# Strassen's seven block products in part of a down projection, on a kernel bound by TensorE

## The edit

In the last six units of rows (units 16 to 21 of 22, that is 12 row blocks, the hidden activations of the last three FFN tiles) the down projection takes two column tiles together. Two row blocks, two token halves and two column tiles make a 2 x 2 by 2 x 2 product of blocks: eight block products, now computed as seven (Strassen's method, in Winograd's form). Six row units in each of two pairs of column tiles make twelve such groups. The four sums of activation blocks are made by VectorE once for each FFN tile (`add_forms`) and split in two parts by ScalarE and VectorE. The four sums of weight blocks are made by VectorE for each group, in place in the ring (`split_seven`): the two loaded units take slots 0 and 1, the sums go into slots 2 and 3, so that a group takes four slots and two loads. The seven products of a pair accumulate in seven banks (four `tb` banks and three `acc` banks), and VectorE adds them together once a pair (`combine`, `combine_first`). The order of the units changes so that plain units lie between the groups. The `x` buffer holds some of the sums meanwhile: `x` is written to device memory at the FFN's start and read back in the second pair. Three loops of two turns become straight code.

```diff
+FORMS = 4
+FORM_TILES = 3
+FORM_UNITS = range((FT - FORM_TILES) * 2, FT * 2)
+def down_order():
+    order = []
+    for pair in range(2):
+        a, b = 2 * pair, 2 * pair + 1
+        plain = lambda t, first, end: [("plain", t, i) for i in range(first, end)]
+        seven = lambda i: [("seven", pair, FORM_UNITS[i])]
+        order += plain(a, 0, 4) + seven(0) + plain(a, 4, 8) + seven(1) + plain(a, 8, 12) + seven(2) + plain(b, 0, 4) + seven(3)
+        order += plain(b, 4, 8) + seven(4)
+        if pair == 0:
+            order += plain(b, 8, 12) + seven(5) + plain(a, 12, 16) + plain(b, 12, 16)
+        else:
+            order += plain(b, 8, 11) + plain(a, 12, 13) + seven(5) + plain(a, 13, 16) + plain(b, 11, 16)
+    return order
...
+            def split_seven():
+                first, wide, second = c.n["raw"], slice(0, UNIT), slice(N, UNIT)
+                a, b, outside, chained = ((first + i) % RING for i in range(4))
+                landed = lambda i: 16 * ((first + i) // RING + 1)
+                unit = c.n["unit"]
+                def remainder(i, at):
+                    dve.wait_ge(hi_ready, unit + i + 1)
+                    return dve.tensor_tensor(lo[:, i, at], raw[:, i, at], hi[:, i, at].bitcast(F32), ALU.subtract)
+                dve.wait_ge(raw_loaded[a], landed(0))
+                dve.wait_ge(raw_loaded[b], landed(1))
+                dve.wait_ge(unit_split, first - 1)
+                dve.tensor_tensor(raw[:, outside, :].rearrange("p (a n) -> p a n", a=2), raw[:, b, :].rearrange("p (a n) -> p a n", a=2),
+                                  raw[:, a:b + 1, 0:N], ALU.subtract).then_inc(raw_loaded[outside], 16)
+                remainder(b, second)
+                dve.wait_ge(raw_loaded[outside], landed(2))
+                dve.wait_ge(unit_split, first)
+                dve.tensor_tensor(raw[:, chained, 0:N], raw[:, b, second], raw[:, outside, 0:N], ALU.subtract).then_inc(sum_written, 1)
+                dve.wait_ge(sum_written, c.up("sum_written"))
+                dve.tensor_tensor(raw[:, chained, second], raw[:, a, second], raw[:, chained, 0:N], ALU.subtract)\
+                    .then_inc(raw_loaded[chained], 16)
+                remainder(a, wide).then_inc(unit_split, 2)
+                remainder(outside, wide).then_inc(unit_split, 1)
+                remainder(chained, wide).then_inc(unit_split, 1)
...
+            def add_forms(i):
+                block = lambda tt, e: blocks_in[:, :, tt * P:(tt + 1) * P].rearrange("p i (j e t) -> p e j i t", j=2, e=2)[:, e]
+                form = lambda f: forms[:, f].rearrange("p j (i t) -> p j i t", i=4)
+                dve.tensor_tensor(form(2), block(0, 0), block(1, 0), ALU.subtract)
+                chain(dve.tensor_tensor(form(0), block(1, 0), block(1, 1), ALU.add))
+                chain(dve.tensor_tensor(form(1), form(0), block(0, 0), ALU.subtract))
+                dve.tensor_tensor(form(3), block(0, 1), form(1), ALU.subtract).then_inc(forms_ready, 1)
...
+            def combine(pair):
+                dve.wait_ge(unit_used, RING + LAST_SEVEN[pair])
+                dve.wait_ge(shared_copied, pair + 1)
+                chain(dve.tensor_tensor(outer[:, 0, :], tb[:, 1, :], shared[:], ALU.add))
+                dve.tensor_tensor(inner[:], tb[:, 2, :], outer[:, 0, :], ALU.add)
+                chain(dve.tensor_tensor(outer[:, 0, :], tb[:, 3, :], outer[:, 0, :], ALU.add))
+                chain(dve.tensor_tensor(outer[:, 1, :], tb[:, 3, :], inner[:], ALU.add))
...
+                dve.tensor_tensor(acc[:, 2:4, :], acc[:, 2:4, :], outer[:], ALU.add).then_inc(sums_added, 1)
...
+            def seven_products(pair, i, first, last):
+                form, j = divmod(i - FORM_UNITS[0], 2)
...
+                for groups in (((tb[:, 0, :], plain(0, 0), 0, first, last), (acc[:, 0, :], plain(1, 0), 1, False, False)),
+                               ((acc[:, 2, :], summed(3), 1, first, last),),
+                               ((tb[:, 3, :], summed(0), 0, first, last), (tb[:, 2, :], summed(2), 1, first, last)),
+                               ((tb[:, 1, :], summed(1), 0, first, last), (acc[:, 1, :], plain(1, 1), 1, False, False))):
+                    s = c.slot("unit", RING)
+                    pe.wait_ge(hi_ready, c.up("unit"))
+                    for dst, (h, l), w, start, _ in groups:
+                        pe.matmul(dst, h, hi[:, s, w * N:(w + 1) * N], start=start, stop=False, skip_group_check=True)
+                        pe.matmul(dst, l, hi[:, s, w * N:(w + 1) * N], start=False, stop=False, skip_group_check=True)
+                    pe.wait_ge(unit_split, c.up("raw"))
+                    for dst, (h, l), w, _, stop in groups:
+                        mm = pe.matmul(dst, h, lo[:, s, w * N:(w + 1) * N], start=False, stop=stop, skip_group_check=True)
+                    mm.then_inc(unit_used, 1)
...
+            act.dma_start(x_rows, x[:]).then_inc(x_moved, 16)
...
+            act.dma_start(x[:], x_rows).then_inc(x_moved, 16)
```

More of the change, by code:

```diff
@@ L122, in spaced @@
     return [first + i * units // n for i in range(n)]
+FORMS = 4
+DOWN0 = FFN0 + FT * 16
+FORM_TILES = 3
[13 more added lines that the diff above has]
+    return order
+DOWN = down_order()
+DOWN_AT, _at = {}, DOWN0
+for _step in DOWN:
+    DOWN_AT[_step] = _at
+    _at += 4 if _step[0] == "seven" else 1
+POOL0 = _at
+SEVEN_AT = [DOWN_AT[step] for step in DOWN if step[0] == "seven"]
+HALVED = [at + 1 for at in SEVEN_AT]
+LAST_SEVEN = [max(DOWN_AT[step] for step in DOWN if step[0] == "seven" and step[1] == pair) + 4 for pair in range(2)]
+FIRST_DONE = [max(DOWN_AT[step] for step in DOWN if step[0] == "plain" and step[1] == 2 * pair) + 1 for pair in range(2)]
+PAIR_DONE = [max(DOWN_AT[step] for step in DOWN if step[0] == "plain" and step[1] == 2 * pair + 1) + 1 for pair in range(2)]
+assert PAIR_DONE[1] == POOL0 and all(at % RING == 0 for at in SEVEN_AT)
 LATE = spaced(GATES0 + 20, 44, 44) + spaced(MERGE0, 32, 30) + spaced(OUT0, 24, 22) + spaced(FFN0 + 8, 128, 32)
@@ L328, in two_blocks @@
         x3q = sb("x3q", [P, 8, T], at=free)
+        forms = sb("forms", [P, FORMS, 2, P], at=tok_at + TT * N * 4)
+        formh, forml = ([sb(f"form{part}{i}", [P, FORMS, 2, P], F32R, at=at) for i, at in enumerate(ats)] for part, ats in (
+            ("h", (x_at, x_at + 8 * KB, h_at + 16 * KB)), ("l", (x_at + 4 * KB, x_at + 12 * KB, h_at + 20 * KB))))
+        outer = sb("outer", [P, 2, N], at=h_at + 4 * KB)
+        inner = sb("inner", [P, N], at=sgt_at)
+        shared = sb("shared", [P, N], at=sgt_at + 2 * KB)
+        x_rows = nc.dram_tensor("x_rows", (P, TT, D), F32, kind="Internal").ap()
         fmix0 = [sb("fmix0a", [P, 2 * N], at=h_at), sb("fmix0b", [P, 2 * N], at=free + 2 * FK * T * 4)]
@@ L387, in two_blocks @@
         unit_used = sem("unit_used")
+        sum_written = sem("sum_written")
+        forms_ready = sem("forms_ready")
+        form_hi = sem("form_hi")
+        form_split = sem("form_split")
+        sums_added = sem("sums_added")
+        first_summed = sem("first_summed")
+        shared_copied = sem("shared_copied")
         acc_free = [sem(f"acc_free{i}") for i in range(4)]
@@ L610, in _ @@
                 load(wa[RING_MODS + unit][:, 0:4 * 80 if unit in NARROW else UNIT])
-            stream(wa, RING_MODS + FFN0, STREAM)
+            at = RING_MODS + FFN0 + 2 * KD + FT * 16
+            stream(wa, RING_MODS + FFN0, at)
+            for kind, _, _ in DOWN:
+                for _ in range(1 if kind == "plain" else 2):
+                    load(wa[at])
+                    at += 1
+                if kind == "seven":
+                    c.up("unit", 2)
+            stream(wa, at, STREAM)
             stream(wb, 0, B_UNITS)
@@ L766, in split @@
                 for _ in range(units):
-                    n = 4 * 80 if c.n.get("unit", 0) in NARROW else n_wide
+                    n = slice(0, 4 * 80 if c.n.get("unit", 0) in NARROW else n_wide)
+                    if c.n.get("unit", 0) in HALVED:
+                        n = slice(N, UNIT)
                     c.up("raw", MODS.get(c.n.get("unit", 0), 0))
@@ L774, in split @@
                     act.wait_ge(unit_used, c.at("unit") + 1)
-                    act.activation(hi[:, s, 0:n], raw[:, r, 0:n], ACT.Copy).then_inc(hi_ready, 1)
+                    act.activation(hi[:, s, n], raw[:, r, n], ACT.Copy).then_inc(hi_ready, 1)
                     c.up("unit")
@@ L1164, in hidden @@
             def hidden(n, turned):
-                split(16)
+                split(FFN0 + 16 * n + 28 - c.n["unit"])
                 hidden_hi(n, turned)
@@ L1172, in _, with round_forms @@
             read_out(lambda tt: sgt[:, tt, :], 0, ACT.Silu)
-            for n in range(FFN_MOD - 1):
+            def round_forms(i):
+                act.wait_ge(forms_ready, i + 1)
+                if i == 0:
+                    act.wait_ge(x_moved, 32)
+                act.activation(formh[i][:], forms[:], ACT.Copy).then_inc(form_hi, 1)
```

(168 more changed lines are left out.)

22 lines of the change are left out of this document (14 added, 8 removed).

## What the kernel has to compute

```python
h2 = rms_norm(x, g_pre_ffn[l]) * (1 + scale_f) + shift_f
f = (jax.nn.silu(h2 @ w_ffn_gate[l]) * (h2 @ w_ffn_up[l])) @ w_ffn_down[l]   # (256 x 5632) @ (5632 x 2048)
x = x + gate_f * rms_norm(f, g_post_ffn[l])
```

## Baseline

| what | before |
| --- | --- |
| time, median of three runs | 2342.95 us |
| lowest and highest | 2342.09, 2345.71 us |
| the profiled execution: its span | 2345.4 us |
| TensorE busy | 2321.1 us (99%) |
| TensorE's share of the chain that ended last | 87% |
| VectorE busy | 1650.9 us (70%) |
| ScalarE busy | 1127.3 us (48%) |
| splitting `lo` on VectorE | 968.9 us, 1209 ns each |
| splitting `hi` on ScalarE | 842.8 us, 1048 ns each |
| HBM read | 534.91 MB, 229 GB/s over the span |

### One profiled run, no edit

The page is one execution under the profiler, slowest core; times in us unless marked ns, Lnnn a source line. Parts: engine busy times, 40 slices in busy tenths (PEclk is TensorE's granted clock), DMA queues, the critical chain, the costliest instruction groups (busy, mean ns, idle before and its releaser), DMA issues.

```text
span 2345.4 us, 31395 instructions
## 1 busy us (share of the span) xinstructions
PE 2321.1 (99%) x10755; PEld 1903.5 (81%) x10755; DVE 1650.9 (70%) x2103; ACT 1127.3 (48%) x1431; POOL 447.3 (19%) x878
## 2 busy tenths in 40 slices
PE   8999999999999999999999999999999999999998
PEld 6877788887878888888888888888888888888887
DVE  5887899999876666655544456676765577888764
ACT  4544545543574444444444455444744444544654
POOL 0001001423002112112100001111121135687310
PEclk9999999999999999999999999999999999999999
DMA  9986469999957777876655657666566666666564
GB/s 392 393 321 203 156 242 371 348 346 340 370 186 252 263 258 237 266 234 196 235 197 190 196 169 232 210 220 216 182 210 216 201 211 202 196 199 192 184 210 155
DMA packets 175644, 562.65 MB, mean 240 GB/s; under 512 B 30464, under 2 KB 34848, under 8 KB 174880
## 3 DMA queue, kind: packets, MB, share of 16 engines
q1 hardware_dynamic: 145584, 528.28, 66.4%
q0 software_dynamic: 27136, 23.91, 3.5%
q10 hardware_dynamic: 2800, 8.81, 1.1%
HBM read 534.91 MB, written 2.11 MB: 229 GB/s over the span
## 4 chain that ended last, share of the span: by engine, by line
PE 87%; DVE 5%; DMA 4%; issue 2%; ACT 1%; POOL 0%; ACTq 0%; SPq 0%; DVEq 0%
PE acc L2543 27%; PE acc L2550 26%; PE acc L2544 26%; DMA raw<-in_wa_dram 2%; DVE lo L1505 2%; DVE macc L1541 1%; PE tb L2628 1%; DMA start_raw<-in_wa_dram 1%; ACT hi L775 1%; PE tb L3163 1%; PE tb L2544 0%; PE tb L2543 0%; PE tb L2550 0%; PE tb L2676 0%; PE acc L2601 0%
## 5 line engine op out<-in xcount | busy, mean ns | idle before, releaser
L1505 DVE TENSOR_TENSOR lo<-raw,hi 128x1024 fp32r<-128x1024 f32 (+1 forms) x808 | 968.9, 1209 | 546.4 <-ACT hi L775 542.5
L775 ACT ACTIVATE hi<-raw 128x1024 fp32r<-128x1024 f32 (+1 forms) x808 | 842.8, 1048 | 969.4 <-PE acc L2550 663.8
L2543 PE MATMUL acc<-hi,Hh 128*128 128x512 f32 x1928 | 757.9, 393 | 2.0 <-DVE v L1796 1.2
L2544 PE MATMUL acc<-hi,Hl 128*128 128x512 f32 x1928 | 751.6, 390 | 0.0
L2550 PE MATMUL acc<-lo,Hh 128*128 128x512 f32 x1928 | 516.2, 390 | 4.0 <-DVE lo L1505 4.0
L2543 PEld LDWEIGHTS acc<-hi,Hh 128*128 128x128 f32 x1928 | 362.6, 188 | 83.3 <-issue 6.3
L2550 PEld LDWEIGHTS acc<-lo,Hh 128*128 128x128 f32 x1928 | 361.9, 188 | 80.3 <-DVE lo L1505 4.8
L2544 PEld LDWEIGHTS acc<-hi,Hl 128*128 128x128 f32 x1928 | 362.6, 188 | 74.0 <-issue 0.2
L2543 PE MATMUL acc<-hi,hbh 128*128 128x512 f32 x512 | 202.7, 396 | 0.0
L2544 PE MATMUL acc<-hi,hbl 128*128 128x512 f32 x512 | 199.6, 390 | 0.0
L690 POOL DMA_DIRECT2D tok<-sgt x176 | 86.0, 497 | 495.8 <-DVE sgt L1634 382.3
(11 more groups left out here) (406 smaller groups left out, 2274.1 us busy)
## 6 DMA issues: line engine op xcount, KB each, us to landing
raw<-in_wa_dram SPq DMA_DIRECT2D x680, 512.0 KB, 4.4
late_raw<-in_wa_dram SPq DMA_DIRECT2D x96, 512.0 KB, 6.5
raw<-in_wb_dram SPq DMA_DIRECT2D x96, 512.0 KB, 4.3
start_raw<-in_wa_dram SPq DMA_DIRECT2D x64, 512.0 KB, 7.8
raw<-in_wc_dram SPq DMA_DIRECT2D x64, 512.0 KB, 4.2
tok<-sgt POOLq DMA_DIRECT2D x416, 32.0 KB, 4.5
landed<-sgt POOLq DMA_DIRECT2D x192, 32.0 KB, 4.0
pt_landed<-att_parts POOLq DMA_DIRECT2D x192, 12.0 KB, 3.0
```

What stands on the lines that cost most here:

```text
L775: act.activation(hi[:, s, 0:n], raw[:, r, 0:n], ACT.Copy).then_inc(hi_ready, 1)
L1505: dve.tensor_tensor(lo[:, s, 0:n], raw[:, r, 0:n], hi[:, s, 0:n].bitcast(F32), ALU.subtract)\
L2543: pe.matmul(dst(tt), a, hi[:, s, w], start=first and i == 0, stop=False)
L2544: pe.matmul(dst(tt), b, hi[:, s, w], start=False, stop=False)
```

## Forecast, written ahead of the run

The prediction took TensorE to bound the kernel where the change acts: 2342.95 - 8.1 for 36 fewer matmuls + 1.5 for stalls = 2336.3 us, range 2333.3 to 2344.

## On the chip

Run time went up by 0.54%.

| | before | after |
| --- | --- | --- |
| time, median | 2342.52 us (4 runs, 2342.04 to 2345.71) | 2356.53 us (4 runs, 2354.26 to 2360.80) |
| ratio after / before | | 1.0054, 95% interval 1.0043 to 1.0066 |
| profiled execution: its time, its span | span 2345.4 us | 2360.80 us, span 2358.8 us |
| matmuls on TensorE | 10755 | 10719 |
| VectorE busy | 1650.9 us | 1716.1 us |

The kernel got slower by 0.54%. The 36 matmuls are gone, and yet the down projection is 8.6 us longer in the profiled pair. It also starts 3.6 us later. The profiled execution is the slowest of the four, so its pauses may be somewhat longer than those of the median.

The account below looks back on a forecast made before the run.

Parts of the forecast that it names:

- The matmuls saved: TensorE in the twelve groups: 21 matmuls each in place of 24, 36 x 0.2256 = 8.1 us off, all on the path.
- VectorE's work fits on average: VectorE in the down projection: about 12 us of work in a TensorE period of 15.6 us, so it fits on average.
- The slack at the next load: Ring, load behind a group: slots free at 9.6 us, `hi` there at 14.7, TensorE wants it at 15.6; 0.9 us left.
- The stalls at 1.5 us in all: TensorE stalls where something extra falls in: last hidden tile's remainder and sums, reading back of x; 1.5 us in all.
- The reading back of x among the loads: Down projection: 2 MB of x read back could use up the 0.9 us; priced within the 1.5 us of stalls.
- The rival that the prediction priced: Groups: VectorE's chain and load 1.8 us later, TensorE waits 0.9 at each of twelve, reading back several more; 2346 us, no chance given.

## Afterwards

### Why the prediction was wrong

The forecast was 2336.3 us, range 2333.3 to 2344, faster most likely; the time was 2356.53, slower by 0.54%.

**The matmuls saved: right.** It reckoned 36 matmuls at 0.2256 us, 8.1 us, all on the path. With the pauses taken away, once by leaving out the sums of weight blocks and once by halving the weight loads, the down projection took 232.8 and 232.9 us against 240.77 before, 7.9 us less. The whole kernel then took 2336.9 and 2337.4 us, ratios 0.9970 (0.9957 to 0.9982) and 0.9973 (0.9964 to 0.9983), where 8.1 us less would be 0.9965.

**VectorE's work fits on average: right.** Adding another 9.0 us of useless work to it changed nothing (2344.95 against 2345.10 us).

**The slack at the next load: the step that failed.** The prediction counted one landing in a period of four plain units and a group: slots freed at 9.6 us, a load landing 4.0 us later, a rounding of 1.06, so `hi` at 14.7 against TensorE's 15.6, which would leave 0.9 us. That check starts each group with VectorE as far ahead as in the old order, and never asks whether it gets back there by the next group. The round is closed: the load behind a group has to land, be rounded and split, the slot has to be loaded a second time for the next group's units, and only behind that second landing does VectorE's serial chain of sums and remainders start, at whose end the slots open again. With two landings of 4.4 to 4.7 us the round took 16.2 to 16.5 us in the chain of waits, against TensorE's 15.6. What looked like 0.9 us of slack is a deficit of about 0.7 us in each of the rounds followed. The length of a landing was a part of this: it was taken from the kernel before, 4.0 us, where slots opened one by one. With two landings of 4.0 in place of 4.5, the same round would be about 15.3 us, by an estimate from the three rounds, and would just fit. The change opens the slots of a group together, its loads then keep the DMA engines full for 8 us (share 0.98, 332 GB/s) behind 4 us of silence, and in this traffic the landings were longer. Whether the burst made them so is open: in the kernel before, loads issued one by one took about 3.2 us in some stretches of this stage and 4.2 to 4.5 in others.

**The stalls at 1.5 us in all: mis-sized, by more than ten times.** They are 12.7 us (the measured 0.54%) + 6.3 us (the kernel without pauses, 0.27% under before) = 19.0 us. By the runs: leaving out the two transfers of x gave back 9.4 us, moving the load of the gain another 2.8, and shortening the landings in the ring the last 6.8 (ratios 1.0002 to 0.9973). Each of the three is known to some 3 or 4 us.

**The reading back of x among the loads** was named as a danger, but priced as if the loads still had their lead. In the kernel before, with the same 2 MB read back in the same stage, it costs nothing; behind the groups TensorE stood for 5.1 us and then ran at the lower clock. **The store of x was overlooked**, though it too is 2 MB beside the weight loads: four loads issued 2.6 to 6.7 us behind it took 8.3 to 8.9 us to land. It costs about the same with or without groups, 2.8 to 2.9 us of standing and a slow stretch; the kernel before with both transfers took 2348.06 us, 0.15% more. **The load of the gain** (1 MB) was old work: in the kernel before a weight load issued with it took 8.3 us, and TensorE did not wait. The change put it at the moment at which the first group frees its slots, where it cost 2.8 us.

The rival that the prediction priced (a group's chain 1.8 us late, a wait of 0.9 at every group, the reading back on top, 2346 us) was near the mechanism, waits at every group, and was still 10 us short. Its waits alone, 2342.95 - 8.1 + 12 x 0.9, make 2345.7, so the several more for the reading back are not in its 2346, and it left out the store, the gain and the clock.

The main cause of the measured outcome: the groups turn the ring of four slots into a closed loop of load, split, load, sum and split that is slower than TensorE (16.4 us a round against 15.6), so its 6.8 us eat most of the 8.1 saved; and three large transfers, placed where the weight loads could not bear them, cost 12.2 more (9.4 + 2.8). The loop is shown by halving the weight loads of this stage with all compute instructions kept (ratio 0.9973 against 1.0002, 2337.44 us against 2345.10) and the transfers by leaving out the two of x (2347.88 us against 2356.53) and moving that of the gain (2345.10).

### What to carry to other kernels

Where a change gives a ring new work, reckon the whole round, from a slot's load to the same slot's next load at the same place of the pattern, with every landing in it, and compare it with the time of the bottleneck engine over that round; the slack at one point says nothing about the next round. A busy share of 64 to 75% on the helping engine is no sign that it keeps up when its work is serial behind loads, and a DMA share of 0.54 over 60 us is no sign of spare bandwidth when it is made of full and silent stretches. And before any large transfer is added or moved, ask how much lead the small loads have at that very place: the same 2 MB was free in one place and cost 5 us of standing in another.

### What the runs showed of the hardware

- A 256 KB load landed in 3.0 us and one of 512 KB in 4.5 (medians, in the same stage of two kernels that differ in this alone): halving the bytes took a third off.
- After a pause of 5.1 us, and after the one of 2.9 us behind the store, the granted clock fell to the lower level, 0.50, for several us; after a pause of 3.1 us, at 1166 us behind the first group, it did not fall. In the kernel without the transfers of x the pause at the same place was 2.9 us, and there it did fall. The length of a pause alone did not decide it. A row each for the third pause and what followed, then the stretch behind the same pause in the kernel without the transfers:

```profile
1166.00:1169.00 3.00, 0.69 (x4) 0.23 (x2) 0.00 (x0) 0.34 (x1) 0.00 (x0) 1.00 1.00 403
1171.00:1175.00 4.00, 4.00 (x19) 3.30 (x18) 3.68 (x3) 2.73 (x3) 0.00 (x0) 1.00 0.85 247
```

```profile
1165.50:1168.50 3.00, 2.79 (x7) 2.22 (x8) 2.74 (x3) 2.42 (x4) 0.00 (x0) 0.50 0.88 321
```

- Matmuls that change bank and operand from one to the next, in a group, cost no more than others: with 36 of them fewer and no delays left the stage took 7.95 us less, where 36 x 0.2267 us is 8.2.
